# Two chained transformer blocks on one core: the first norm of block two, a norm guard and one low part are reordered

**Profiler page.** How to read it: one execution, slowest core, us unless ns; L and a number is a source line. 1 busy time by engine, 2 the same in 40 slices (tenths; PEclk the granted TensorE clock), 3 DMA queues, 4 the chain that set the end, 5 groups by cost and what they waited for, 6 DMA issues and landing times.

```text
span 1553.8 us, 20988 instructions
## 1 busy us (share of the span) xinstructions
PE 1538.8 (99%) x7716; PEld 1299.0 (84%) x7716; DVE 1000.4 (64%) x1207; ACT 672.0 (43%) x1105; POOL 504.1 (32%) x285
## 2 busy tenths in 40 slices
PE   8999999999999999999999999999999999999998
PEld 7888888888788888888888898988888988888886
DVE  5554876455477776877664737357356677777776
ACT  5342665254444443434533433643324454434442
POOL 1442000000037776865400000020013047777761
PEclk9999999999999999999999999999999999999999
DMA  6422135221312323222332222243334222213132
GB/s 249 150 77 74 42 109 192 80 81 55 135 55 108 109 109 109 108 108 86 112 109 82 56 95 78 86 163 110 108 124 148 82 108 89 86 57 123 80 111 79
DMA packets 44710, 160.16 MB, mean 103 GB/s; under 512 B 5553, under 2 KB 5753, under 8 KB 44241
## 3 DMA queue, kind: packets, MB, share of 16 engines
q1 hardware_dynamic: 40608, 144.82, 28.0%
q0 software_dynamic: 4016, 14.18, 2.6%
HBM read 156.80 MB, written 3.76 MB: 103 GB/s over the span
## 4 chain that ended last, share of the span: by engine, by line
PE 93%; DVE 3%; ACT 2%; DMA 1%; issue 1%; POOL 0%; DVEq 0%; ACTq 0%; SPq 0%; POOLq 0%
PE banks L1281 29%; PE banks L1283 29%; PE banks L1282 29%; PE banks L1459 1%; DVE nmax L2316 1%; DVE w_lo L2010 1%; DMA w_raw<-in_weights 1%; PE banks L1395 0%; DVE banks L2315 0%; PE banks L1618 0%; PE banks L1629 0%; PE banks L1634 0%; PE banks L1568 0%; PE banks L1610 0%; DVE p_a L2330 0%
## 5 line engine op out<-in xcount | busy, mean ns | idle before, releaser
L1281 PE MATMUL banks<-act_hi,w_hi 128*128 128x512 f32 (+1 forms) x1088 | 412.8, 379 | 3.1 <-DVE act_lo L2194 3.1
L1283 PE MATMUL banks<-act_hi,w_lo 128*128 128x512 f32 (+1 forms) x1088 | 410.4, 377 | 0.0
L1282 PE MATMUL banks<-act_lo,w_hi 128*128 128x512 f32 (+1 forms) x1088 | 410.3, 377 | 0.0
L2010 DVE TENSOR_TENSOR w_lo<-w_raw,w_hi 128x1024 fp32r<-128x1024 f32 x208 | 273.8, 1322 | 184.7 <-ACT w_hi L1670 180.8
L1670 ACT ACTIVATE w_hi<-w_raw 128x1024 fp32r<-128x1024 f32 x208 | 218.7, 1059 | 233.9 <-DMA w_raw<-in_weights 188.4
L1281 PEld LDWEIGHTS banks<-act_hi,w_hi 128*128 128x128 f32 x1088 | 204.9, 188 | 40.5 <-issue 2.5
L1283 PEld LDWEIGHTS banks<-act_hi,w_lo 128*128 128x128 f32 x1088 | 204.8, 188 | 37.7
L1282 PEld LDWEIGHTS banks<-act_lo,w_hi 128*128 128x128 f32 x1088 | 205.0, 188 | 36.4
L1281 PE MATMUL banks<-w_hi,a_hi 128*128 128x512 f32 x392 | 152.8, 390 | 0.0
L1283 PE MATMUL banks<-w_hi,a_lo 128*128 128x512 f32 x392 | 152.8, 390 | 0.0
L1282 PE MATMUL banks<-w_lo,a_hi 128*128 128x512 f32 x392 | 152.7, 390 | 0.0
(11 more groups left out here) (359 smaller groups left out, 2417.3 us busy)
## 6 DMA issues: line engine op xcount, KB each, us to landing
w_raw<-in_weights SPq DMA_DIRECT2D x208, 512.0 KB, 3.7
w_down<-in_weights SPq DMA_DIRECT2D x56, 512.0 KB, 6.3
wide<-share_dram POOLq DMA_DIRECT2D x3, 1024.0 KB, 11.3
x_tok<-in_x SPq DMA_DIRECT2D x4, 512.0 KB, 5.1
w_first<-in_weights SPq DMA_DIRECT2D x4, 512.0 KB, 7.8
x_tok<-in_x POOLq DMA_DIRECT2D x4, 512.0 KB, 5.0
out<-x_tok SPq DMA_DIRECT2D x8, 256.0 KB, 2.0
skew_dram<-bias_dram POOLq DMA_DIRECT2D x1, 1536.0 KB, 12.0
```

Of the source, the lines that this page charges most:

```text
L1281: pe.matmul(out_ap, lhs[0], rhs[0], start=start, stop=False, skip_group_check=goes_on)
L1282: pe.matmul(out_ap, lhs[0], rhs[1], start=False, stop=False, skip_group_check=goes_on)
L1283: return pe.matmul(out_ap, lhs[1], rhs[0], start=False, stop=stop, skip_group_check=goes_on)
L2010: dve.tensor_tensor(w_lo[:, slot, :], landed(kind, raw), w_hi[:, slot, :], ALU.subtract).then_inc(lo_w, 1)
```

**Starting point.**

| what | value |
|---|---|
| median of three runs | 1556.6 us (1555.39 to 1557.24) |
| the profiled execution's own time | 1555.59 us |
| its span, first to last instruction | 1553.8 us |
| PE busy | 1538.8 us, 99% of the span |
| DVE, ACT, POOL busy | 1000.4, 672.0, 504.1 us |
| mean granted clock of TensorE | 1.000 |

**Reference program.**

```
x = first_block(x, mem, ...)      # self-attention + gated linear attention, cross-attention, MLP
    # ends with   rms_norm(x, norm_final)
h = second_block(x, ...)
    # begins with n = rms_norm(h, norm_mix_pre);  proj = n @ w_in
    # later       h = h + rms_norm(mix_out, norm_mix_post)
    #             n2 = rms_norm(h, norm_mlp_pre);  hid = relu(n2 @ w_up)**2 ...
rms_norm(x, g) = x * rsqrt(mean(x*x) + 1e-6) * g
```

**Change tried.** It has four edits.

1. `load2` is cut in two. `row2` is still loaded at the old place; the other six loads come behind POOL's product for tile 0, half 0.
2. POOL's products for tiles 1 to 3 (half 0, mode `final`) also wait until VectorE's final form `h_tok` of the tile before is made.
3. In `again`, the guard leaves VectorE: ScalarE adds epsilon to the first half's sum itself, between its two squares, and no longer waits for VectorE.
4. For p = 3, the low part of unit one stays ahead of `shares(3)`; that of unit two goes behind `shares(3)`, the evacuation of the first `vx` step and `sa_out(2)`. The high parts stay where they are.

```diff
-        sq = s.add("square", counts={"sq_sum": 1}, mode=mode, n=tt, half=half, ...)
+        behind = [s.counts["xn"], 0] if mode == "final" and half == 0 and tt > 0 else None
+        sq = s.add("square", counts={"sq_sum": 1}, held=behind, mode=mode, n=tt, half=half, ...)
...
     def again(tt):
-        made = [s.counts.get("sq_sum", 0), 0]
-        guard(("again", tt), ("sq_sum", made), (tt, tt + 1), EPS)
-        st = s.add("again", (), {"rstd": 1, "sq_sum": 2}, n=tt, xrows=s.applied[tt], mean=s.added["again", tt])
+        st = s.add("again", (), {"rstd": 1, "sq_sum": 2}, n=tt, xrows=s.applied[tt])
...
             first = s.items.pop()
-            s.add("split", splits=first.splits)
+            s.add("split", splits=first.splits, splits_lo=first.splits[0:1])
+            second = first.splits[1:]
             first.splits = first.splits_lo = ()
             shares(p)
             s.items.append(first)
             sa_out(p - 1)
+            s.add("split", splits=[], splits_lo=second)
             go(steps, 1)
             weights(p)
...
             square("final", tt, 0, next(steps), 1)
+            if tt == 0:
+                s.add("load2", n=1, ready=s.loop_done)
...
+    def load_gain(taken):
+        s.loop_done = taken
+        s.add("load2", n=0, ready=taken)
+
+    run_mlp("x", load_gain, first_end)
...
# ScalarE, again
+                        if half == 0:
+                            act.wait_ge(sq_sum, at(st.sq_sum, turn, 1))
+                            then(act.activation(halves[0], halves[0], ACT.Identity, scale=1.0, bias=eps[:, 0:1]))
                     act.wait_ge(sq_sum, at(st.sq_sum, turn, 2))
-                    act.wait_ge(mean_made, at(st.mean, turn, 1))
...
# GpSimd, square
                     wait_ready(pool, st.ready, turn)
+                    if st.held is not None:
+                        pool.wait_ge(xn_made, at(st.held, turn, 1))
```

More of the change, by code:

```diff
@@ L490, in square @@
         s.gained[mode, tt] = made[0]
-        sq = s.add("square", counts={"sq_sum": 1}, mode=mode, n=tt, half=half, row_n=row_n, made=made, ready=[(st.bank, st.fill[0], 1)])
+        behind = [s.counts["xn"], 0] if mode == "final" and half == 0 and tt > 0 else None
+        sq = s.add("square", counts={"sq_sum": 1}, held=behind, mode=mode, n=tt, half=half, row_n=row_n, made=made, ready=[(st.bank, st.fill[0], 1)])
         if half == 1 and (mode, tt) not in s.added:
@@ L798, in make_schedule @@
     s.gemm("up", "T", "act", ready=act_ready, pairs=True)
-    run_mlp("x", lambda taken: s.add("load2", ready=taken), first_end)
+    def load_gain(taken):
+        s.loop_done = taken
+        s.add("load2", n=0, ready=taken)
+    run_mlp("x", load_gain, first_end)
     go(s.project0, 16)
@@ L2530, in handle @@
                     pool.dma_start(x[:, st.n, :], a["x"][P * st.n:P * st.n + P, :]).then_inc(x_back[st.n], 16)
+                elif k == "load2" and st.n == 0:
+                    wait_ready(pool, st.ready, turn)
+                    pool.dma_start(row2[:], a["norm_mix_pre_2"].partition_broadcast(P)).then_inc(row2_in, 16)
                 elif k == "load2":
                     wait_ready(pool, st.ready, turn)
-                    pool.dma_start(row2[:], a["norm_mix_pre_2"].partition_broadcast(P)).then_inc(row2_in, 16)
                     pool.dma_start(cosine[:], a["cosine"]).then_inc(b2_in, 16)
```

**Outcome.** About level: a run takes 0.16% more time than it did.

| what | before | after |
|---|---|---|
| median | 1556.34 us (1555.39 to 1557.24, 20 runs) | 1559.05 us (1557.28 to 1560.30, 20 runs) |
| profiled execution, its span | 1555.59, 1553.8 us | 1557.69, 1555.9 us |

The ratio is 1.0016, with an interval of 1.0010 to 1.0023: the change makes the kernel slower by 2.7 us of the medians, where +1.6 was forecast. 1559.05 lies inside the range and inside the forecast's own range.

What follows compares the result with a forecast made beforehand. PE, busy 1538.8 of 1553.8 us, bounds the kernel; only its waits matter. Terms -0.81 (edits 1, 2), -0.1 (edit 3) and +2.5 (edit 4) sum to +1.6: median 1558.2 us, range 1555.0 to 1560.2.

Steps and rivals of the forecast that it cites:

- the forecast's own range: Whole kernel, median: 1556.9 to 1559.8 us, from edit 4's bounds, edit 1's 0 and scatter; the forecast's chance 0.72.
- -0.81: Edits 1 and 2, first norm of block two: PE's wait for the first `h_tok` goes in full, -0.81 us.
- -0.1: Edit 3, `y_tok`: first wait shrinks by 0.18 us, a new one of 0.1 comes; about -0.1 us.
- +2.5: Edit 4, unit four: late load makes PE wait; `sa_pv` later, +2.5 us including the won 0.54 for `p_a`.
- Edit 4's steps: Unit four: load issued at 240.7, copy 3.9 us later, PE waits some 2.9 us, `sa_pv` starts at about 248.6.
- the first rival: Unit four's load is not late, so all three PE waits shrink: -1.45 us, 1555.2 us; chance 0.14.
- the third rival: Behind edit 4's wait: TensorE's clock falls, +3.85 us on top, 1562.0 us; chance 0.04.
- its two stretches: PE idle 1.04 us over 299 to 305 and 1.49 over 417 to 424 us, called spread waits; clock stayed 1.00.
- 0.97 us for edit 1: First norm of block two: ScalarE's square, and the chain up to `h_tok`, can begin 0.97 us sooner.
- 0.49 for edit 2: First norm of block two: without POOL's tile 1 product beside it, `h_tok` takes 1.28 us instead of 1.77.
- The second rival: Edit 2 makes POOL late: tile 2's product held up, costing 1.28 us; +2.9 us, 1559.5 us; chance 0.10.
- the new wait of 0.1 for tile 1: Edit 3: PE's transposes of tile 1 wait 0.1 us for the second half of `y_tok`.

Runs made afterwards that it cites:

- the wait filled: Changed kernel plus twelve matmuls of 512 columns on TensorE right before its wait for unit four's low part, against the kernel before: 1557.79 against 1556.16 us.
- the own buffer: Whole change with a buffer and semaphore of its own for unit four's load, against the kernel before: 1554.28 against 1556.15 us.
- the late load: Kernel before with only unit four's load waiting for one low part more, against the kernel before: 1562.46 against 1556.15 us.
- edit 4 with the wait filled: Edit 4 alone plus twelve matmuls on TensorE right before its wait for unit four's low part, against the kernel before: 1558.43 against 1556.08 us.

**Why the prediction was right, and where it was short.**

**The sum was right for a clock that stays up.** It said +1.6: -0.81, -0.1, +2.5. With the wait filled the whole change is at +1.6, and the six executions of the changed kernel with a mean clock of 0.999 have a median 1.6 above the 1556.34 of before.

**Edit 4's steps held one by one.** The load was to leave at 240.7 and left at 241.30; VectorE, on which it hangs, was 0.59 late in this execution (first low part at 234.96 against 234.37 in the earlier trace rows; PE was 0.34 late), so on the old time that is 240.71. ScalarE's copy began 3.70 us behind it (3.9 taken); PE waited 2.95 us (2.9); `sa_pv` came 2.67 later (2.5). With the own buffer this chain is gone and the result is that of the first rival, whose sum was -1.45: measured -1.9.

**The step that fell short is the third rival's.** It had the mechanism, the wait in edit 4 makes TensorE's clock fall, with a chance of 0.04 and a price of 3.85 us; the sum put it at nothing. It belonged in the sum, with a smaller price: the clock fell in the one profile each of edit 4 alone and of the late load, and in one of two of the whole change. There the six matmuls took 2.45 - 1.68 = 0.77 us more and `sa_pv` 3.11 - 2.41 = 0.70 more, 1.5 together and not 3.85, because the clock came back inside `sa_pv`. The 1.1 us missing from the forecast (+2.7 against +1.6) fit this term as a median over executions, though the matmuls gave back only 0.7 on the same chip, inside the scatter. The prediction called the idle time of its two stretches spread; that of the first is in fact one wait of the kernel before:

```profile
304.16 0.47 PE L1281 MATMUL banks<-act_hi,w_hi 128*128 128x512 f32 x1 [1.02 <-DVE act_lo L2194]
```

So these rows spoke for single waits of up to 1.02 us and for none of 2.9. The prediction said itself that this is longer than what they show, and then gave the low chance all the same.

The Trainium skill (TensorE: Matmul & The Clock Gate, Part 1) says that an idle TensorE falls to half its clock and returns after sustained work. The runs agree in kind: 0.64 over 246 to 250 us behind a wait of 2.62 us and 1.00 from 254 on. The length of the wait alone did not decide it here: the clock fell behind 2.62 us in one execution of the changed kernel and stayed behind 2.95 in another.

**Edits 1 and 2 held**, for the reasons given. By PE's transposes of the first `h_tok` (744.67 against 741.88 without the wait) the profile after is 2.79 us later at this place: the first product starts at 734.69 on the old time (734.5 forecast), the form at 740.10 (739.9) and ends at 741.38 (741.2), 0.5 us ahead of PE. That the two edits need each other was not in the sum: by its steps, 0.97 us for edit 1 and 0.49 for edit 2, edit 1 alone would have taken away the whole wait of 0.81. Edit 1 alone left 0.53, because the form met tile 1's product from its start on; edit 2 alone left 0.34, about the 0.81 - 0.49 of its step.

**The second rival fell.** No product of POOL was late: 1.28 to 1.29 us each, and no wait for `h_tok`. The Trainium skill's rule (SBUF — State Buffer, Who interferes with whom), that of a VectorE instruction with two SBUF inputs and a GpSimd one that reads SBUF the second blocks, agrees with the form of 2.40 us that began within 0.02 us of a product of 1.29; the two records are too close to say which came first.

**Edit 3** did at PE's first wait what was forecast, 0.2 us, less than these runs can time; the new wait of 0.1 for tile 1 that the sum set against it is not in PE's list.

What stays open: what decides in which executions the clock falls, what made four executions of edit 4 with the wait filled as long as without, and the scatter ahead of 238 us, 0.5 us between the two profiles of the changed kernel and 1.5 us over all fourteen.

**What to carry to other kernels.**

An instruction that frees a buffer is not moved alone: the refill that waits for it moves too, and its price is the load's flight with all that stands behind it, against the cover it had; a buffer of its own for that one load turned +2.7 into -1.9 us. A single wait of TensorE can cost half its length again or more in the matmuls behind it (2.65 us behind 3.8, 1.4 behind 2.78, 1.5 behind 2.62; nothing behind 1.2), so price the granted clock as well, and if the wait can't be removed, matmuls whose sums nobody uses can keep the clock up. Of two edits that meet at one engine, look at each alone: here the first alone moved a form into a collision that the second removes.

**What the runs showed of the hardware.**

TensorE's granted clock fell from 2.4 to 1.2 GHz at single waits of 2.62, 2.78 and 3.8 us, and in another execution not at one of 2.95; it did not fall behind 1.2 us, nor where twelve matmuls of 2.88 us filled the stretch. At the wait of 2.62 us it fell only half a microsecond after the wait had ended, so the matmuls that paid were those behind it. A load made late, with a wait of 3.8 us, cost 6.3 us in all. The other surprise is a VectorE instruction of 1.28 us that takes 2.40 when a GpSimd product of 1.29 us begins within 0.02 us of it.
